# Steps 0 to 7 of an attention and pooling kernel in the slot order of the later steps

## The edit

`LEAD` is the number of steps in the old slot order; it goes from 8 to 0. So TensorE, ScalarE and VectorE all take the later steps' branch from the first slot: products of the slot before (straight halves), both scores, products (crossed halves), then all projections, over two banks. In the later order the scores of both halves have tiles of their own. `crossed(u - 1, ...)` and `straight(u - 1, ...)` are left out in slot 0, where there is no slot before. For a `spread` whose row is kept in `rb`, the bank counts as free after VectorE's first copy out of it, and the copies that follow read that row in SBUF and not the bank.

```diff
--- before.py
+++ after.py
@@ -119,7 +119,7 @@
 
 
 
-LEAD = 8
+LEAD = 0
 
 
 def buffer_of(u):
@@ -315,6 +315,9 @@
                 self.mark(("e",) + key, ("td", "ta")[key[2]], free=key)
             elif key[0] == "wf":
                 self.mark(("wfe", key[1]), ("wfD", "wfA")[key[1] % 2], free=key)
+            elif key[0] == "rb" and key[1] in STEP_OF:
+                self.mark(("rbn", key[1]), "rbn", free=key)
+                self.mark(("rbe", key[1]), "rbe")
             elif key[0] in ("rb", "rc", "fl"):
                 self.mark((key[0] + "e",) + key[1:], key[0] + "e", free=key)
             else:
@@ -1211,12 +1214,12 @@
                 else:
                     if u > 4 * LEAD:
                         straight(u - 1, 0)
-                    straight(u - 1, 1)
+                        straight(u - 1, 1)
                     scores(u, 0)
                     scores(u, 1)
                     if u > 4 * LEAD:
                         crossed(u - 1, 0)
-                    crossed(u - 1, 1)
+                        crossed(u - 1, 1)
                     for key in first_groups(S + 1, p) + second_groups(S + 1, p):
                         project(key)
         for half in range(2):
@@ -1508,6 +1511,8 @@
             if b in STEP_OF:
                 S, lo = (0, 512 * b) if b < 2 else (STEP_OF[b], 128)
                 DVE.tensor_copy(out=rb[S % 3][:, lo:lo + n], in_=src[:, 0:n]).then_inc(sem("rbn"), 1)
+                dve.wait_ge(*K.at["rbn", b])
+                src = rb[S % 3][:, lo:lo + n]
                 if 1 <= b < 8:
                     if S >= 2:
                         dve.wait_ge(*K.at[("e",) + last_use[S - 2]])
```

## The computation

```python
h = _rmsnorm(x, norm_gain[l])
z = h @ w_in[l]
a_in, a_gate, q, k, v, b_gp, g_logits = jnp.split(z, splits, axis=-1)
y_a = (_multiscale_pool(a_in, w_pool[l], pool_scale[l]) * jax.nn.silu(a_gate)) @ w_proj_a[l]
att = _dilated_attention(q.reshape(shp), k.reshape(shp), v.reshape(shp), rel_bias)
y_b = (att * jax.nn.silu(b_gp)) @ w_proj_b[l]
gates = jax.nn.sigmoid(g_logits.reshape(B, S, 2, D) + b_gate[l])
merged = gates[:, :, 0] * y_a + gates[:, :, 1] * y_b
x = x + merged @ w_out[l]
# after the layer: _rmsnorm(x, final_gain)
```

## Where the time went without the edit

| | before |
|---|---|
| median of 3 runs | 1384.93 us (1384.42 to 1384.96) |
| profiled execution, its own time | 1385.01 us |
| its span, slowest core | 1384.0 us (cores 1372.2 to 1384.0) |
| TensorE busy | 1340.1 us, 97% |
| VectorE busy | 818.5 us, 59% |
| ScalarE busy | 605.0 us, 44% |
| GpSimd busy | 370.1 us, 27% |
| TensorE busy from 120 to 180 us, 240 to 300, 300 to 360 | 59.90, 57.72, 55.86 of 60 us |
| granted clock in the same three stretches | 1.00, 0.97, 0.97 |
| ScalarE busy in the same three stretches | 34.16, 32.87, 23.69 us |
| VectorE busy in the same three stretches | 29.77, 29.61, 25.70 us |

### Its profile

One profiled execution on the slowest core, in us unless ns is written; L12 is line 12 of the kernel. 1 busy time (PEld: TensorE's weight loads), 2 busy tenths in 40 slices (PEclk: granted clock), 3 DMA queues, 4 the chain that ended last, 5 costly groups with the idle time before them and its releaser, 6 DMA issues.

```text
span 1384.0 us, 26276 instructions; the slowest of 8 cores (1372.2 to 1384.0 us)
## 1 busy us (share of the span) xinstructions
PE 1340.1 (97%) x8912; PEld 668.7 (48%) x8912; DVE 818.5 (59%) x1195; ACT 605.0 (44%) x844; POOL 370.1 (27%) x329
## 2 busy tenths in 40 slices
PE   6699999998999999999999999999999999999997
PEld 3344444444555555555555544444444444444443
DVE  4535555453555565555656578857575757584635
ACT  4355555553453343333333342244444444444445
POOL 1000222221123433211111106633333333333320
PEclk9899999999999999999999999999999999999999
DMA  9667766665587767778787679656564656554442
GB/s 260 149 140 167 194 166 165 157 172 128 107 175 161 160 130 151 134 127 149 128 160 128 107 172 220 163 178 175 155 187 154 184 159 182 161 144 133 143 144 92
DMA packets 160626, 216.69 MB, mean 157 GB/s; under 512 B 48830, under 2 KB 94407, under 8 KB 160368
## 3 DMA queue, kind: packets, MB, share of 16 engines
q1 hardware_dynamic: 116592, 141.18, 36.1%
q0 software_dynamic: 31536, 39.72, 20.8%
q10 hardware_dynamic: 12368, 34.11, 8.4%
HBM read 203.21 MB, written 50.94 MB: 184 GB/s over the span
## 4 chain that ended last, share of the span: by engine, by line
PE 87%; DMA 5%; SPq 2%; DVE 2%; issue 2%; ACT 1%; POOL 0%; ACTq 0%; DVEq 0%; POOLq 0%
PE p_pj L920 13%; PE p_pj L928 10%; PE p_st L1104 8%; PE p_od L1063 5%; PE p_pj L939 5%; PE p_pj L936 4%; PE p_pj L1104 4%; PE p_st L920 4%; PE p_st L1115 4%; PE p_st L1126 4%; PE p_od L1104 3%; PE p_st L1015 3%; PE p_st L1048 3%; PE p_st L939 2%; PE p_pj L1015 2%; DMA s_stgf<-w_in 2%
## 5 line engine op out<-in xcount | busy, mean ns | idle before, releaser
L1353 ACT ACTIVATE s_psb<-p_st 128x1024 bf16<-128x1024 f32 x192 | 182.5, 985 | 257.4 <-PE p_st L1048 143.1
L928 PE MATMUL p_pj<-s_xnb,s_ws 128*128 128x320 bf16 (+2 forms) x992 | 165.4, 315 | 0.3
L920 PE MATMUL p_pj<-s_ws,s_xnb 128*128 128x512 bf16 x688 | 162.9, 383 | 0.0
L1904 POOL TENSOR_TENSOR s_merged<-s_mg 128x512 bf16<-128x512 f32 x64 | 84.9, 1327 | 268.2 <-DVE s_mg L1698 246.9
L1640 DVE TENSOR_TENSOR s_pmb<-s_psb,s_masks 128x1024 bf16<-128x1024 bf16 x128 | 88.9, 694 | 93.6 <-ACT s_psb L1353 93.1
L1914 POOL TENSOR_TENSOR s_o<-s_o,s_o 128x512 f32<-128x512 f32 x60 | 106.1, 1768 | 81.1 <-DMA s_o<-o_scr 76.5
L1649 DVE COPY s_odb<-p_od 128x1024 f32<-128x1024 f32 x96 | 117.1, 1220 | 15.5 <-PE p_od L1063 10.0
L928 PEld LDWEIGHTS p_pj<-s_xnb,s_ws 128*128 128x128 bf16 x992 | 93.9, 97 | 66.8 <-issue 3.6
L1873 POOL TENSOR_SCALAR s_ws<-s_stg,s_cst 128x512 bf16<-128x512 f32 x48 | 77.7, 1629 | 177.8 <-DMA s_stg<-w_in 177.8
L1063 PE MATMUL p_od<-s_pmb,s_va 64*128 64x192 bf16 (+2 forms) x1920 | 107.6, 227 | 9.9 <-DVE s_pmb L1640 6.7
L1541 DVE TENSOR_TENSOR s_kb<-p_pj,s_rb 128x320 bf16<-128x320 f32 (+2 forms) x124 | 65.4, 528 | 56.1 <-PE p_pj L928 56.1
(11 more groups left out here) (263 smaller groups left out, 2191.5 us busy)
## 6 DMA issues: line engine op xcount, KB each, us to landing
o_scr<-s_odb SPq DMA_DIRECT2D x192, 128.0 KB, 3.9
s_o<-o_scr SPq DMA_DIRECT2D x90, 256.0 KB, 5.9
s_rowb<-x ACTq DMA_DIRECT2D x38, 512.0 KB, 10.2
s_xt<-x_nat SPq DMA_DIRECT2D x32, 512.0 KB, 5.5
s_xnb<-x_res POOLq DMA_DIRECT2D x48, 320.0 KB, 6.5
s_xres<-x SPq DMA_DIRECT2D x28, 512.0 KB, 5.1
out<-s_xres SPq DMA_DIRECT2D x28, 512.0 KB, 3.0
s_stg<-w_in ACTq DMA_DIRECT2D x12, 1024.0 KB, 12.1
```

Of the source, the lines that this page charges most:

```text
L920: ins = PE.matmul(out, lhsT=xtokens(S, t, dc), rhs=w[:, 2, dc, :] if kind == "v" else wai[:, dc, :], start=(dc == 0), stop=(dc == 7))
L928: ins = PE.matmul(out[:, 0:n], lhsT=w[:, 0, dc, 128 * p:128 * p + 128], rhs=x[:, dc, c0:c0 + n], start=(dc == 0), stop=(dc == 7))
L1353: ACT.activation(out=psb[n % 2][:, :, 0:m], in_=st_of(u, half)[:, :, 0:m], func=AF.Exp, scale=0.125).then_inc(sem("exp"), 1)
L1904: POOL.tensor_tensor(out=merged[c % 2][:, oc, :], in0=mg[m % 2][:, 0, :], in1=mg[m % 2][:, 1, :], op=ALU.add).then_inc(sem("mrg"), 1)
```

## A guess before measuring

Steps 0 to 7 were taken as bound by TensorE. Burst gain less bank waits plus other waits gone, 10 - 6.5 + 4 = 7.5 us less, gave 1377.5 us, range 1370 to 1384.5.

## On the chip

Run time stayed within half a per cent, down by 0.3%.

The changed kernel took 1382.7 us in the median of 18 runs, the kernel before 1385.09 us beside it. Five executions of the changed kernel and one of the kernel before were disturbed by a lower clock on one die and the medians contain them; without them the ratio is 0.997, 95% interval 0.9959 to 0.998. That is 4.2 us less, between 2.8 and 5.7 us. The profiled execution took 1380.62 us, with a span of 1379.6 us on its slowest core (1361.5 to 1379.6 us over the cores). TensorE was busy for 1327.8 us of it, against 1340.1 us before.

What follows compares the result with a forecast made beforehand.

Steps and rivals of the forecast that it cites:

- the burst: Steps 0 to 7: one row-tiled stretch of 1.21 us replaces two totalling 1.53; about 0.32 us saved per slot, 10 us.
- bank waits: Spread, flip or columns behind the window matmuls wait for the query projection's bank: about 0.6 us in some 11 slots, 6.5 us.
- other waits: TensorE's three waits for masked tiles, 6.7 us, and the lower clock behind them: about half to go, 4 us.
- The early release of spread's bank: Slots with a spread: freeing its bank early keeps the following key projection from adding to the wait; no size given.
- The feared outcome: ScalarE, squares between evictions, returns banks late: 0.4 us more in 32 slots, twice the waits, 1391 us; slower had chance 0.08.

## Afterwards

### Why the kernel became a little faster, and which terms of the prediction missed

The prediction was 1377.5 us, 7.5 us less than before, as a sum of three terms: 10 us saved by the burst, 6.5 us lost to bank waits, and 4 us of other waits gone. The ratio measured was 0.997 (0.9959 to 0.998), 4.2 us less, between 2.8 and 5.7 us. The sign was right, the measured 1382.7 us lies in the predicted range of 1370 to 1384.5 us, and the two mechanisms, fewer stretches of row-tiled matmuls against a wait for a bank in eleven slots, were right. The third mechanism, that other waits would go, was not: they moved. And 7.5 us lies outside the interval, and each of the three sizes was off: the gain by 5 us, the bank waits by 3 us, the other waits by nearly 4 us. The first error has the other sign than the two others and made up for most of them, which was luck.

**The main cause.** TensorE is the bound in steps 0 to 7 (busy for 59.90 of 60 us from 120 to 180 us before the change), and it goes in and out of row-tiled matmuls once in a slot instead of twice. That shortens an ordinary slot, in which TensorE waits for nothing in either kernel, from 8.91 to 8.47 us. In 11 of the 32 slots this gain is outweighed by a wait for a bank, and such a slot is 0.4 us longer than before. The parts can be told apart by the length of each slot, from the first row-tiled matmul of one to that of the next, taken on the core where it is shortest. The 32 shortest lengths sum to 289.1 us before. With the bank change alone (old order, two banks) they sum to 299.8 us, 10.7 us more; the change without its early release sums to 284.7, so the new order at two banks is worth 15.1 us; the early release brings it to 283.8. The three parts, +10.7, -15.1 and -0.9, make the -5.3 us between the kernels, and the interval of 2.8 to 5.7 us holds it. Two small things blur this: 0.3 us of the 15.1 is products that moved from step 7 into the first slot of step 8 (6.16 us with the old order at two banks, 6.49 us after the change), and a wait of 0.54 us in that slot of the kernel before is gone.

**The burst, predicted at 10 us, is worth 15.** The prediction priced the merging of two row-tiled stretches of 0.76 and 0.77 us into one of 1.21 us, 0.32 us a slot. That part held: the burst takes 1.21 us in the changed slots too. It left out the edges. A 512-wide key projection that is followed by a row-tiled stretch takes 1.82 us from its start to that of the next kind, and 1.73 us where another projection follows. Timeline of the kernel before, then of the changed one:

```profile
315.90 1.89 PE L928 MATMUL p_st<-s_xnb,s_ws 128*128 128x512 bf16 x8
317.72 0.34 PE L1063 MATMUL p_od<-s_pmb,s_va 64*128 64x128 bf16 x6
```

```profile
135.72 1.89 PE L931 MATMUL p_pj<-s_xnb,s_ws 128*128 128x512 bf16 x8
137.45 1.89 PE L923 MATMUL p_pj<-s_wai,s_xnb 128*128 128x512 bf16 x8
```

This 0.09 us and the 0.33 us of the stretches (0.77 twice, less 1.21) make the 0.44 us by which the ordinary slot shrank, but for the rounding of the starts. In the later slots of step 7, where the keys come in narrower pieces, it shrank by 0.32 us only. Slots directly behind a spread shrank by up to 0.64 us; what made them longer before was not tested. In the first slot 0.65 us went, as its products now come one slot later. The Trainium skill, "TensorEngine Tiling (Array Packing)", Key Properties, says that changing the tiling mode drains TensorE. The traces agree with a price for each change: 15 more matmuls in the same stretch cost 0.44 us (1.21 less 0.77), and a second stretch of 15 costs 0.77 us.

**The bank waits, predicted at 0.6 us each and 6.5 us in all, cost 0.86 us each and 9.5 us in all.** Their place and number were right: seven spreads, three flips and the columns, each behind the short window matmuls. The size was the end of the query eviction less the next start of TensorE behind the windows. It left out the hand-over from the end of the eviction to the waiting matmul, 0.15 us (114.61 to 114.76 in the changed kernel), and it took the next start from a row-tiled matmul, 0.35 us behind the windows, where a spread starts 0.26 us behind them. With these 0.15 and 0.09 us the predicted 0.6 becomes 0.85 us. With two banks and the old order the same eleven slots grew by 9.5 us, and with the spread moved ahead of the queries five of its seven slots shrank by 0.75 us, so the wait is due to the order of bank uses. The Trainium skill, "Perfetto Trace Analysis", section Matmuls, advises that independent matmul groups rotate through different banks so that an eviction overlaps the next group. The traces agree for the long projections, which wait for no bank in ordinary slots, and show the limit: over two banks a group of 0.35 us cannot hide a 0.69 us eviction.

**Other waits, predicted to give 4 us, gave 0.3.** The prediction read the waits of the slowest core, 6.7 us for masked tiles. Against the shortest slot lengths the eight cores lost 0.1 to 9.8 us in steps 0 to 7 to stray waits, which meet a slot on some cores and not on others, and the slowest had the 9.8; the mean was 3.2 us before and 2.8 us after. Each is the mean of one execution, and the changed kernel without its early release had 3.0 us and with the spread moved 4.2 us, so no gain can be told from none. On the slowest core itself the loss fell from 9.8 to 4.2 us, but behind step 7 the new slowest core took 4.4 us more than the old one. What changed is the kind of wait: over the eight cores TensorE's waits for masked tiles in these steps fell from 20.9 us to none, and waits of up to 3.1 us for evictions by ScalarE came in their place, 14.2 us in all (before, none was longer than 0.3 us). One of these waits shows why it did not go. Before, the row load that ScalarE's squares need came late, the exponential behind the squares came late with it, and TensorE waited 2.14 us for the masked tile (core 5):

```profile
252.16 1.06 ACT L1288 ACTIVATE s_rowb<-s_rowb 96x1024 f32<-96x1024 f32 x1 [3.21 <-DMA s_rowb<-x]
...
253.21 1.00 ACT L1353 ACTIVATE s_psb<-p_st 128x1024 bf16<-128x1024 f32 x1
...
254.31 1.00 DVE L1640 TENSOR_TENSOR s_pmb<-s_psb,s_masks 128x1024 bf16<-128x1024 bf16 x1 [4.67 <-ACT s_psb L1353]
...
255.57 0.34 PE L1063 MATMUL p_od<-s_pmb,s_va 64*128 64x192 bf16 x4 [2.14 <-DVE s_pmb L1640]
```

After the change the exponentials are ahead of the squares, as predicted, but an eviction stands behind them. The windows need its bank, and TensorE waits 2.55 us there (core 3):

```profile
252.86 1.06 ACT L1291 ACTIVATE s_rowb<-s_rowb 96x1024 f32<-96x1024 f32 x1 [4.04 <-DMA s_rowb<-x]
...
253.91 0.67 ACT L1317 ACTIVATE s_ur<-p_pj,s_rs 128x512 bf16<-128x512 f32 x1
...
254.72 0.64 PE L1006 MATMUL p_pj<-s_band,s_ur 128*128 128x72 bf16 x5 [2.55 <-ACT s_ur L1317]
```

The wait moved from the masks to the banks. That the late load is behind both is read from the two traces; no run took the load away.

**The early release of spread's bank** was said to keep the next key projection from waiting. With it undone only one of the slots behind a spread grew, by 0.7 us, the one where a flip follows the spread. In the others the late copies end before their bank is wanted.

**The feared outcome**, ScalarE giving banks back late in many slots (1391 us), did not come: ordinary slots run at 8.47 us without a wait. Late evictions by ScalarE appear in single slots of some cores. The longest stand behind a late transfer: the row load on cores 3 and 7, and on core 0 a store of pooling rows that ScalarE's eviction waited for, which cost TensorE 3.07 us:

```profile
313.57 0.69 ACT L1325 ACTIVATE s_apb<-p_pj,s_psh 128x512 f32<-128x512 f32 x1 [6.48 <-DMA ap_scr<-s_apb]
```

### What to carry to other kernels

When a reordering costs banks, walk the bank rotation of each kind of slot and look for a short group between a long one and the next use of its bank: each such place costs the time from the start of the short group to the end of the eviction (0.96 us here, 113.65 to 114.61), plus the hand-over (0.15 us), less the time that the short group would have taken anyway (0.26 us), which is 0.85 us, while ordinary slots cost nothing. Count transitions between tiled and untiled matmuls with both edges, from start to start of whole slots and not from the stretches alone. Take the waits that a change may remove from all cores and not from the slowest, which is the slowest in large part because of its stray waits (9.8 us against a mean of 3.2 here).

### What the runs showed of the hardware

The lengths of undisturbed slots are the same on all cores to about 0.02 us: a slot with a full spread and no flip takes 10.31 to 10.33 us in the changed kernel on every core that meets no stray wait, and 10.31 to 10.33 us in the same kernel without its early release. So an effect of 0.1 us in such a slot can be read from one profile of all cores, where the time of the kernel has an interval about 3 us wide or more. It does not hold where most cores are disturbed: the slot with the columns takes 9.47 to 13.78 us in the changed kernel. A lower clock behind a wait adds to its cost: on the core that waited 2.55 us, the burst that followed took 2.24 us (255.30 to 257.54) and not 1.21, and the granted clock from 240 to 300 us was 0.97, against 1.00 in the same stretch on a core without this wait.
